# Two-layer decoder step on eight cores: low parts of the attention output weights made after the last gate value, and the first three output products worked in high passes first

## What was changed

Three edits. VectorE makes all the low parts of output weights that belong to the attention stage (o0 to o5) in one run behind the loop, so behind the last silu, where it made those of o0 to o3 between the gate instructions. ScalarE makes a step's weight high parts ahead of the step's y_high, where it made them behind. TensorE works o0, o1 and o2 as high passes (W high by both parts of y) of k 0 to 3, then high passes of k 4 to 7, and then the low passes (W low by y high) of all k of the three products; the low passes end each product.

```diff
--- before.py
+++ after.py
@@ -912,11 +912,11 @@
                         gate_tanh(G1 + t, 2 * KT + t, "y1")
                     if i == n + 2:
                         o_tiles(STEPS[-1])
-                    for t in tiles_in(i):
-                        y_high("y1", t)
                     if i < KT:
                         for j in highs_in(G1 + i):
                             split_high(j)
+                    for t in tiles_in(i):
+                        y_high("y1", t)
 
 
             act.wait_ge(dve_setup.sem, 2)
@@ -1226,8 +1226,6 @@
                         silu(KT + i - 2, TO)
                     if i == len(STEPS) + 2:
                         silu(2 * KT - 2, TO)
-                        for w in lows_in(G1 + i):
-                            split_low(w)
                     if i == len(STEPS) + 3:
                         silu(2 * KT - 1, TO)
                     if 0 <= j < KT:
@@ -1248,8 +1246,12 @@
                     if after is not None and after != "samples":
                         for u in (2 * after, 2 * after + 1):
                             unit_divide(u)
-                    if i <= KT and i != len(STEPS) + 2:
-                        for w in lows_in(G1 + i):
+                    for w in lows_in(G1 + i):
+                        if WBLOCKS[w][0] != "o":
+                            split_low(w)
+                for i in range(KT + 1):
+                    for w in lows_in(G1 + i):
+                        if WBLOCKS[w][0] == "o":
                             split_low(w)
 
             n_set = [0]
@@ -1446,14 +1448,18 @@
                 at = HALO if kind in "qg" else 0
                 return lambda k: (BHI[:, k, at:at + w], BLO[:, k, at:at + w])
 
-            def high_passes(p, k1):
+            def high_passes(p, k1, k0=0, ready=None):
 
                 j, row = weights_of(p - BASE)
                 of = operands(p)
-                pe.wait_ge(w_hi.sem, w_hi.at(j + 1))
-                if BEFORE[p] is not None:
-                    pe.wait_ge(proj_free.sem, proj_free.at(BEFORE[p] + 1))
-                for k in range(k1):
+                if not k0:
+                    pe.wait_ge(w_hi.sem, w_hi.at(j + 1))
+                    if BEFORE[p] is not None:
+                        pe.wait_ge(proj_free.sem, proj_free.at(BEFORE[p] + 1))
+                for k in range(k0, k1):
+                    if ready is not None:
+                        done, n = ready(k)
+                        pe.wait_ge(done.sem, done.at(n))
                     for n, x in enumerate(of(k)):
                         nc.tensor.matmul(bank(p), w_part(j, 0)[:, row + k, :], x, start=(k == 0 and n == 0), stop=False)
 
@@ -1464,7 +1470,9 @@
                 sem, n = lo_split(j)
                 pe.wait_ge(sem.sem, sem.at(n))
                 for k in range(k1):
-                    nc.tensor.matmul(bank(p), w_part(j, 1)[:, row + k, :], of(k)[0], start=False, stop=False)
+                    ins = nc.tensor.matmul(bank(p), w_part(j, 1)[:, row + k, :], of(k)[0], start=False, stop=(k == KT - 1))
+                if k1 == KT:
+                    ins.then_inc(proj_done.sem, 1)
 
             def project(p, ready=None, k0=0, k1=None, frees=False):
 
@@ -1674,7 +1682,11 @@
                             low_passes(p + i, half)
                             project(p + i, None, half)
                     elif m == 0:
-                        together(p, RING_BANKS, in_order("y1"), KT // 2)
+                        for k0, k1 in ((0, KT // 2), (KT // 2, KT)):
+                            for i in range(RING_BANKS):
+                                high_passes(p + i, k1, k0, None if i else in_order("y1"))
+                        for i in range(RING_BANKS):
+                            low_passes(p + i, KT)
                     elif m >= RING_BANKS:
                         project(p)
                 elif kind in "Pp":
```

## The computation

```python
def _mixer_b(u, kbuf, vbuf, w_in, sinks, w_out):
    proj = u @ w_in                       # q, k, v, gate
    ...
    o = _sink_attention(qb, band(kb), band(vb), dist, valid[:, None, None], sink, slopes)
    ...
    o = o.reshape(Bn, T, Q_W).astype(u.dtype)
    return (o * jax.nn.silu(gate)) @ w_out, new_k, new_v
```

## The kernel as it stood

| | |
|---|---|
| time before, median of 3 | 535.98 us (534.27 to 537.21) |
| the profiled execution, own time | 540.13 us |
| its span, slowest core (core 0) | 538.3 us |
| spans of the 8 cores | 528.2 to 538.3 us |
| TensorE matmul busy | 511.2 us (95%) |
| VectorE, ScalarE, GpSimd busy | 426.6, 373.6, 263.0 us |
| chain that ended last | TensorE 34%, VectorE 33%, ScalarE 16% |
| stretch 460 to 470 us | TensorE 9.78 of 10 us busy, granted clock 1.00 |
| stretch 470 to 480 us | TensorE 5.87 of 10 us busy, granted clock 0.92 |
| stretch 480 to 490 us | TensorE 10.00 of 10 us busy, granted clock 0.91 |

### Its profile

The page is one execution under the profiler, slowest core; times in us unless marked ns, Lnnn a source line. Parts: engine busy times, 40 slices in busy tenths (PEclk is TensorE's granted clock), DMA queues, the critical chain, the costliest instruction groups (busy, mean ns, idle before and its releaser), DMA issues.

```text
span 538.3 us, 8615 instructions; the slowest of 8 cores (528.2 to 538.3 us)
## 1 busy us (share of the span) xinstructions
PE 511.2 (95%) x3083; PEld 488.0 (91%) x3083; DVE 426.6 (79%) x662; ACT 373.6 (69%) x670; POOL 263.0 (49%) x221
## 2 busy tenths in 40 slices
PE   7789999999999999999998999999999998979996
PEld 6378988999999999999988999999999986879995
DVE  3288999989999999999779877596466888757653
ACT  4367899899988988978987455475345656657542
POOL 0056536644773575359857523433034434856441
PEclk9898999999999999999998999999999999989999
DMA  2498553221233100223232274434346422317102
GB/s 104 160 296 117 46 33 32 50 40 42 31 31 32 30 0 2 79 80 118 78 119 78 79 226 163 135 106 132 109 146 191 162 79 80 118 44 250 60 21 79
DMA packets 21713, 50.83 MB, mean 94 GB/s; under 512 B 4136, under 2 KB 11048, under 8 KB 21544
## 3 DMA queue, kind: packets, MB, share of 16 engines
q1 hardware_dynamic: 21672, 50.30, 34.7%
HBM read 48.67 MB, written 1.62 MB: 93 GB/s over the span
## 4 chain that ended last, share of the span: by engine, by line
PE 34%; DVE 33%; ACT 16%; issue 8%; POOL 3%; DMA 3%; SPq 2%; ACTq 0%; POOLq 0%; DVEq 0%
PE psum L1490 30%; DVE conv_out L1096 9%; DVE root_then_scan L1128 5%; DVE operand_a L1062 3%; DMA w_raw<-w_big 3%; DVE psum L1107 3%; DVE w_split L1073 2%; DVE psum L1079 2%; ACT root_then_scan L840 2%; SPq L532 2%; ACT decay L821 2%; ACT conv_out L803 1%; ACT L811 1%; DVE inv_rms L1067 1%; POOL operand_a L641 1%
## 5 line engine op out<-in xcount | busy, mean ns | idle before, releaser
L1490 PE MATMUL psum<-operand_a,w_split 128*128 128x420 f32 (+4 forms) x1392 | 265.7, 345 | 14.6 <-DVE w_split L1073 5.6
L1490 PEld LDWEIGHTS psum<-operand_a,w_split 128*128 128x128 f32 x1392 | 247.7, 192 | 24.3 <-DVE w_split L1073 9.2
L1490 PE MATMUL psum<-operand_b_hi,w_split 128*128 128x260 f32 (+2 forms) x560 | 119.8, 303 | 0.1
L611 POOL TENSOR_TENSOR square_sum<-square_sum,square 128x420 f32<-128x420 f32 (+3 forms) x55 | 63.1, 1148 | 88.8 <-ACT square L771 87.6
L1490 PEld LDWEIGHTS psum<-operand_b_hi,w_split 128*128 128x128 f32 x560 | 92.7, 188 | 1.9 <-issue 1.4
L1490 PE MATMUL psum<-operand_b_lo,w_split 128*128 128x260 f32 (+2 forms) x280 | 84.0, 300 | 0.0
L1096 DVE SCALAR_TENSOR_TENSOR conv_out<-psum,vec,conv_out 128x416 f32<-128x416 f32 (+1 forms) x120 | 76.3, 636 | 8.6 <-ACT conv_out L803 6.9
L1073 DVE TENSOR_TENSOR w_split<-w_raw,w_split 128x1024 fp32r<-128x1024 f32 x55 | 75.4, 1377 | 4.7 <-ACT w_split L757 4.7
L627 POOL TENSOR_TENSOR conv_lo<-conv_out,conv_hi 128x416 fp32r<-128x416 f32 (+1 forms) x40 | 43.6, 1089 | 64.4 <-ACT conv_hi L763 64.2
L757 ACT ACTIVATE w_split<-w_raw 128x1024 fp32r<-128x1024 f32 x68 | 71.0, 1047 | 4.6 <-DMA w_raw<-w_big 4.6
L620 POOL TENSOR_TENSOR input_then_h<-input_then_h,root_then_scan 128x416 f32<-128x416 f32 (+1 forms) x40 | 52.5, 1323 | 16.5 <-ACT root_then_scan L840 16.5
(11 more groups left out here) (174 smaller groups left out, 777.1 us busy)
## 6 DMA issues: line engine op xcount, KB each, us to landing
w_raw<-w_big SPq DMA_DIRECT2D x68, 512.0 KB, 3.3
x_then_resid<-x SPq DMA_DIRECT2D x24, 210.0 KB, 5.9
w_pairs_raw<-w_pairs SPq DMA_DIRECT2D x8, 256.0 KB, 3.6
x_then_resid<-x SPq DMA_DIRECT2D x8, 208.0 KB, 12.2
x_then_resid<-x SPq DMA_DIRECT2D x8, 194.0 KB, 4.6
y_out<-y SPq DMA_DIRECT2D x4, 260.0 KB
w_ri_raw<-w_ri SPq DMA_DIRECT2D x1, 1024.0 KB, 13.2
p_raw<-p SPq DMA_DIRECT2D x1, 388.0 KB, 6.6
```

Source lines behind the costliest of these rows:

```text
L611: nc.gpsimd.tensor_tensor(ACC[:, 0:w], ACC[:, 0:w], SQ[:, k % 2, 0:w], ALU.add).then_inc(added[o].sem, 1)
L1490: ins = nc.tensor.matmul(bank(p), w_part(j, part)[:, row + k, :], x, start=(k == 0 and n == 0), stop=(k == nk - 1 and n == 2))
```

## Forecast, written ahead of the run

The gate-value chain was taken as the bound from about 469 to 478 us, TensorE afterwards. 0 to 2 us gained against 1.9 to 2.3 us lost gave likeliest +1.5 us: 537.5 us, 8 times in 10 within 534.3 to 540.0 us.

## On the chip

Change in run time: +1.3%.

The changed kernel took 544.85 us (median of 4 runs, 544.27 to 545.16). The ratio to the kernel before is 1.0133, 95% interval 1.0091 to 1.0175: slower, by some 7 us by the ratio. The two medians lie 8.9 us apart, which is still inside that interval. One disturbed run of before, at 566.46 us, is left out of the ratio.

The account below looks back on a forecast made before the run.

Parts of the forecast that it names:

- The chain of gate values: From about 469 to 478 us: last silu some 2.6 us earlier, of which 0 to 2 us should be left.
- the price of one GpSimd instruction: Under VectorE's six splits behind the last silu: three or four GpSimd instructions at about 1 us more each.
- The low passes behind the last y_low: On TensorE, 42 matmuls left instead of 27; the 15 more cost 1.9 to 2.3 us.
- the strongest way to slower: Six splits eat GpSimd's 2.6 us, low clock adds 2 us on 42 matmuls: about 540 us; slower by over 0.5%: 0.33.
- a second price for the 15 matmuls: Behind the last y_low: 2.3 us by the 51 matmuls in 7.91 us, beside 1.9 us by 33 in 4.19 us.

Follow-up runs that it names:

- 8.64 us in one piece: Changed kernel plus one wait for the last y_low ahead of all output products; 543.69 us against 538.54 us for before, ratio 1.0081.
- behind 4.72 us: Changed kernel with TensorE's old order put back, so only the VectorE and ScalarE splits are moved; 539.94 us against 538.48 us for before, ratio 1.0036.

## Looking back

### Why the prediction was wrong

The prediction was 537.5 us within 534.3 to 540.0 us, no change to speak of. The measured 544.85 us, a ratio of 1.0133, lies outside.

**The main cause of the measured outcome is TensorE's granted clock, which fell to 0.81 on all eight cores of the profiled execution between 479 and 487 us and stayed there while the dense matmuls lasted, some 50 us.** The changed kernel was run again, unaltered, in a later session. Its core 0 agrees with the first trace within 0.05 us up to VectorE's read of the fourth output product (486.89 and 486.90 us). Behind it the second one stands at a clock of 1.00 and does 136 matmuls in 16 us where the first, at 0.83 on average, did 124; the spans end at 538.4 and 543.1 us. So 4.7 us of the roughly 7 us are this clock. In that session and one more, on two chips, the change cost 0.30% (0.18 to 0.42%) and 0.28% (0.15 to 0.42%), 1.6 and 1.5 us, with no 0.81. The rest, 7 - 4.7 - 1.6 = 0.7 us, is less than the interval of the ratio leaves open (about 2 us either way).

- **The chain of gate values.** Forecast: without the low weight parts that VectorE made ahead of its work on the last gate product g7, VectorE's last silu comes some 2.6 us earlier, and GpSimd's last y_low (the last operand TensorE waits for) ends between 476.3 and 478.5 us instead of 478.3 us. Measured: silu at 469.72 instead of 473.16 us, last y_low at 476.09 instead of 478.26 us. 0.9 us of that the core had gained ahead of the stage (g7 ended at 467.30 instead of 468.18 us), so the move brought 2.6 us up to the silu and 1.3 us up to the y_low. The direction and the sum were right, the price of one GpSimd instruction was not: three or four at 1 us more each would have taken more than the 2.6 us, and not left 0 to 2 us. The four that overlapped the splits took 0.92 to 1.71 us against 0.73 us, so 0.2 to 1.0 us more each. The six splits took 9.04 us (forecast 8, though two in 2.90 us make 8.7).
- **The low passes behind the last y_low.** Forecast: 15 matmuls more, 1.9 to 2.3 us. Measured: from the end of the last y_low to VectorE's read of the fourth product, a core of before whose clock stayed at 1.00 took 6.5 us (477.33 to 483.81). The change took 8.6 us (475.71 to 484.30) in a run in which TensorE filled its two waits with small matmuls of ones, so that its clock stayed at 1.00 too. So 2.1 us. This term was right.
- **The step that failed: the clock had no term in the sum.** It stood only in "the strongest way to slower", where "the clock stays low after a longer idle time" was to cost 2 us on 42 matmuls. In the runs the clock came with two costs. The first is the half clock around the waits, which belongs into the sum. With the change as it is, in the second session, the stretch from the last y_low to the read of the fourth product takes 10.0 to 10.8 us on the eight cores: 1.4 to 2.2 us (mean 1.9) more than with the waits filled. On core 0 the 18 matmuls behind the last wait took 4.27 us, and 2.41 us when TensorE was kept busy. In the kernel before this loss came on four of eight cores only, 1.5 us each. The forecast had it before its eyes: 51 matmuls in 7.91 us are 0.155 us each, against 0.127 us ahead of the wait, and it used this only as a second price for the 15 matmuls. Adding the small matmuls brought the ratio from 1.0030 to 1.0005 in one session and from 1.0028 to 0.9983 in another, though they do no useful work.
- **The second cost is the lasting 0.81, which was no part of the forecast at all**, and it is what put the time outside the range: 4.7 us over 50 us of matmuls, and not 2 us over 42 of them. It is also not a clock that stays low after idle time. On every core the clock was back at 1.00 for 4.6 to 9.5 us before it fell to 0.81.
- **What the sum should have been.** By the time from g7's end to VectorE's last square (a point near the end), mean of 8 cores: before 59.6 us, the change with the waits filled 59.4 us, the change in the second session 61.3 us. That is +1.7 us, and the ratio of 1.003 is +1.6 us. The parts, in us: chain -1.3, low passes +2.1, half clock +1.9, less the 0.7 that before already lost to it on average, and -0.3 behind the fourth product (42.0 instead of 42.3 us, only in kernels with TensorE's new order; its cause is not known). The forecast of +1.5 us agrees, but by luck: it left out the clock on both sides.

The Trainium skill ("TensorE: Matmul & The Clock Gate", "What's actually happening") says that the clock of an idle TensorE is the lower one and that activity releases the higher; the traces agree for the short effect, with 0.50 over the 18 matmuls behind a wait and 1.00 later. The same page ("Seeing it yourself") tells of a peak-current limit that holds a whole die at 13/16 of the clock once three of its cores run dense matmuls, "a third state beside the table's two". The 0.81 of all cores is that figure, 13/16 being 0.8125. But where the page has dense work on all cores bring it on, the same matmuls on all eight cores ran at 1.00 in the profiled executions of three later sessions here, and in that of before; the measurement decides for those.

**What stays open.** Which condition brings the clock of 0.81. In the four executions of the changed kernel in its first session the mean clock was 0.962 to 0.974 on 8, 4, 8 and 6 of the eight cores, the slowest core among them each time. It was not there in the profiled execution of before in that session, and in none of the 15 executions of the same kernel in two other sessions (0.981 to 0.993). A longer idle time is not enough to bring it: in a session in which the changed kernel didn't show it, TensorE was idle for 8.64 us in one piece and the clock was back at 1.00 behind it, at a ratio of 1.0081. A low clock is also not peculiar to the change: in one execution of the kernel before, the four cores of one die had mean clocks of 0.86 to 0.88, and with TensorE's new order alone two cores once had a mean of about 0.81 over their whole span. So the likeliest rival is that the chip or the moment brought the 0.81, and not the kernel; it is argued and not shown. The waits were not filled in a session that had the 0.81, so whether that would prevent it is open too.

### What to carry to other kernels

Work that TensorE could do while it waits should not be queued behind the wait: here 15 more matmuls stood behind the last operand, cost 2.1 us there, and left gaps behind which the half clock cost another 1.4 to 2.2 us. When a change lengthens or bunches TensorE's waits, put the half clock behind each into the sum, by the matmuls that follow (0.237 us against 0.134 us each here), and check first whether the kernel before already pays it on some cores. A result larger than its mechanism deserves the same kernel in another session before anything is built on it.

### What the runs showed of the hardware

- The same kernel had a ratio of 1.0133 in one session and 1.0030 and 1.0028 in two others; most of the difference is a granted clock of 0.81 against 1.00 over the last 50 us, with 0.133 us a matmul of 260 columns against about 0.121 us. The 0.81 came 4.6 to 9.5 us after the clock had returned to 1.00 from the half clock.
- A fill of small matmuls of ones that ends 0.39 us ahead of the awaited operand keeps the clock at 1.00 and made the time from g7's end to VectorE's last square equal on all eight cores, 59.4 us. A fill that holds TensorE back by 2.7 us gives it all back (1.0041).
- Recovery did not take longer behind a longer idle time: behind 8.64 us TensorE did 20 matmuls in its first 4.28 us, behind 4.72 us 21 in 4.56 us. From the last y_low to the read of the fourth product the kernel with 8.64 us of idle time took 13.7 to 14.5 us; an estimate at full clock is 8.6 + 30 x 0.121 = 12.2 us, so the half clock cost it 1.4 to 2.3 us, as much as the change with its 2.84 us.
